# Attention in a projection-bound encoder layer: both units of a pair turned together, two pairs late, every second tick empty

**Trace summary.** How to read it: one execution, slowest core, us unless ns; L and a number is a source line. 1 busy time by engine, 2 the same in 40 slices (tenths; PEclk the granted TensorE clock), 3 DMA queues, 4 the chain that set the end, 5 groups by cost and what they waited for, 6 DMA issues and landing times.

```text
span 1084.7 us, 16521 instructions
## 1 busy us (share of the span) xinstructions
PE 1063.7 (98%) x5964; PEld 945.6 (87%) x5964; DVE 658.6 (61%) x1047; ACT 527.2 (49%) x1015; POOL 511.0 (47%) x258
## 2 busy tenths in 40 slices
PE   9999999999999999999999899999999999999996
PEld 8877788888889999999888888989898989899895
DVE  6556544554544335321724887877868687787776
ACT  6626555555655312221406754637363644546364
POOL 5512011020203321440914497767786777776773
PEclk9999999999999999999999999999999999999999
DMA  9520010202001211120520231312121221313102
GB/s 301 193 67 13 19 61 1 79 1 78 1 21 60 82 40 59 39 97 11 214 107 1 78 98 59 98 58 77 66 70 58 68 86 39 106 49 97 58 19 116
DMA packets 53494, 77.10 MB, mean 71 GB/s; under 512 B 5696, under 2 KB 32704, under 8 KB 53440
## 3 DMA queue, kind: packets, MB, share of 16 engines
q1 hardware_dynamic: 51216, 72.61, 20.4%
q10 hardware_dynamic: 2224, 3.77, 0.9%
HBM read 73.17 MB, written 3.19 MB: 70 GB/s over the span
## 4 chain that ended last, share of the span: by engine, by line
PE 91%; DVE 4%; issue 2%; POOL 2%; ACT 2%; DVEq 0%; ACTq 0%
PE unit_ps L969 13%; PE unit_ps L970 12%; PE unit_ps L971 12%; PE score_ps L1140 4%; PE score_ps L1139 4%; PE score_ps L1137 4%; PE out_ps L1113 3%; PE turn_ps L1089 3%; PE out_ps L1170 3%; PE out_ps L1172 3%; PE out_ps L1171 3%; PE turn_ps L1170 2%; PE turn_ps L1171 2%; PE turn_ps L1172 2%; PE unit_ps L1140 2%; PE unit_ps L1139 2%
## 5 line engine op out<-in xcount | busy, mean ns | idle before, releaser
L886 POOL TENSOR_TENSOR ring_lo<-ring_whole,ring_hi 128x512 fp32r<-128x512 f32 x108 | 142.5, 1343 | 363.0 <-ACT ring_hi L1278 362.6
L969 PE MATMUL unit_ps<-ring_hi,act_hi 128*128 128x512 f32 x336 | 144.0, 429 | 1.4 <-DVE act_lo L2153 1.4
L970 PE MATMUL unit_ps<-ring_lo,act_hi 128*128 128x512 f32 x336 | 132.1, 393 | 0.0
L971 PE MATMUL unit_ps<-ring_hi,act_lo 128*128 128x512 f32 x336 | 132.1, 393 | 0.0
L917 POOL TENSOR_TENSOR lo_B<-raw_B,w_hi 128x1024 fp32r<-128x1024 f32 x32 | 92.6, 2895 | 39.9 <-ACT w_hi L1287 31.9
L969 PEld LDWEIGHTS unit_ps<-ring_hi,act_hi 128*128 128x128 f32 x336 | 75.2, 224 | 16.6 <-issue 7.0
L969 PE MATMUL unit_ps<-act_hi,ring_hi 128*128 128x384 f32 x256 | 87.0, 340 | 0.4 <-DVE mix_part L2085 0.3
L971 PE MATMUL unit_ps<-act_hi,ring_lo 128*128 128x384 f32 x256 | 85.7, 335 | 0.0
L970 PE MATMUL unit_ps<-act_lo,ring_hi 128*128 128x384 f32 x256 | 85.6, 334 | 0.0
L971 PEld LDWEIGHTS unit_ps<-ring_hi,act_lo 128*128 128x128 f32 x336 | 75.2, 224 | 9.7
L970 PEld LDWEIGHTS unit_ps<-ring_lo,act_hi 128*128 128x128 f32 x336 | 76.1, 226 | 7.8
(11 more groups left out here) (312 smaller groups left out, 2975.6 us busy)
## 6 DMA issues: line engine op xcount, KB each, us to landing
raw_A<-in_w_up SPq DMA_DIRECT2D x32, 512.0 KB, 4.5
raw_B<-in_w_down SPq DMA_DIRECT2D x32, 512.0 KB, 3.2
ring_whole<-in_w_in SPq DMA_DIRECT2D x48, 256.0 KB, 4.8
ring_whole<-in_w_in SPq DMA_DIRECT2D x64, 128.0 KB, 2.7
ring_whole<-in_w_out SPq DMA_DIRECT2D x16, 256.0 KB, 4.0
xT<-in_x_turned SPq DMA_DIRECT2D x16, 192.0 KB, 3.9
x_in<-in_x_prompt SPq DMA_DIRECT2D x4, 512.0 KB, 7.7
ring_whole<-in_w_a_out SPq DMA_DIRECT2D x16, 128.0 KB, 3.1
```

The source lines that it names most:

```text
L886: pool.tensor_tensor(ring_lo[:, slot, :], ring_whole[:, slot, :], ring_hi[:, slot, :].bitcast(F32), ALU.subtract).then_inc(lo_cut, 1)
L969: pe.matmul(out, sta[0], mov[0], start=first, stop=False)
L970: pe.matmul(out, sta[0], mov[1], start=False, stop=False)
L971: return pe.matmul(out, sta[1], mov[0], start=False, stop=last)
```

**Old kernel.**

| what | value |
|---|---|
| time, median of 3 runs | 1088.2 us (1088.15 to 1088.63) |
| profiled execution, its own time | 1086.47 us |
| its span in the trace | 1084.7 us |
| PE busy | 1063.7 us (98%) |
| DVE, ACT, POOL busy | 658.6, 527.2, 511.0 us (61%, 49%, 47%) |
| PE in the chain that ended last | 91% of the span |
| granted PE clock | 0.998 of full speed |

**Reference program.**

```
h = rmsnorm(x);  z = h @ w_in            # q, k, v of branches A and B, gates ga, gb
ya = softmax(q_A k_A^T / 8) v_A @ w_a_out   # 8 heads of 64 on 2 key heads, whole sequence
yb = three groups of 4 heads (band of 129 keys; every 4th; every 16th key),
     each softmax(...) v, joined by the softmax denominators, @ w_b_out
x = x + (sigmoid(ga) * ya + sigmoid(gb) * yb) @ w_out
y = rmsnorm(x + relu(rmsnorm(x) @ w_up)^2 @ w_down)
```

**Change tried.** Ticks are numbered from 0. Before, the tick i turned unit i - 2, an even tick also made the scores and the softmax of pair (i, i + 1), and an odd or even tick made the values of the pair that ends in i - 3. Now an odd tick does nothing. An even tick turns units i - 4 and i - 3, makes the values of pair (i - 6, i - 5), and then the scores and the softmax of pair (i, i + 1). The last tick comes two later. The buffers are as before (four of probabilities, three of transposed ones, two banks each).

```diff
             paired = i < len(units) and i % 2 == 0
-            early = paired and i and units[i - 1][0] != "A"
-            if early:
-                steps.append(("scores_pair", i))
-            if 0 <= i - 2 < len(units):
-                steps.append(("turn_p", i - 2))
-            if paired and not early:
-                steps.append(("scores_pair", i))
+            if i % 2 == 0:
+                steps.extend(("turn_p", u) for u in (i - 4, i - 3) if 0 <= u < len(units))
+            if i % 2 == 0:
+                steps.extend(("pv", u) for u in (i - 6, i - 5) if 0 <= u < len(units))
             if paired:
-                steps.extend([("softmax", i), ("softmax", i + 1)])
-            if 0 <= i - 3 < len(units):
-                steps.append(("pv", i - 3))
+                steps.extend([("scores_pair", i), ("softmax", i), ("softmax", i + 1)])
             if paired and units[i][0] == "A":
                 steps.extend([("divide", i), ("divide", i + 1)])
             state["tick"] += 1
...
-        if classes or state["tick"] < len(units) + 3:
+        if classes or state["tick"] < len(units) + 5:
             attend(1)
             return
```

**Effect.** Run time went up by 1.5%.

The changed kernel took 1105.57 us (median of 4 runs, 1101.81 to 1106.23), the kernel before 1088.18 us: ratio 1.0151, 95% interval 1.0136 to 1.0166. It is 17.4 us slower. The profiled run is the shortest of the four (1101.81 us, span 1100.0 us, mean granted clock 0.995); the other three have spans of 1103.7 to 1104.4 us and clocks of 0.990 to 0.992, against 0.998 in the profiled run of before.

The account below looks back on a forecast made before the run. PE was taken to bound the kernel, busy for all 60 us from 200 to 260 us. The terms summed as 1088.2 + 12 (bank waits) - 3 (fewer breaks) = 1097 us, range 1086 to 1103.

Parts of the forecast that it names:

- which wait, and how long one is: Second turn behind a turn of keys waits for its bank: about 2 us with two weight chunks, about 1 us without.
- the term of 12 us for the waits: Turns of keys on even ticks, about eight, six with chunks: 14 us of PE bank waits, taken as 12.
- the 3 us for fewer breaks: Projection in odd ticks: some 23 breaks by transposes vanish, about 0.12 us each, 2.5 to 3 us gained.
- 0 for the new order: Even ticks, turn, values, scores instead of turn, scores, values: still four switches, so 0, plus or minus 3 us.
- The way to the other side: ACT copies keys in time or chunks are seldom there: waits under 2 us, 1084 us; faster by over 0.2%: 0.14.

**Why the prediction was right in its cause and wrong in its size.**

**The main cause of the measured outcome** is the wait for a transpose bank: with both units of a pair turned back to back, the second turn needs the bank that a turn of keys just before still holds, and ACT copies that bank out last. PE's waits for these copies went from 1.4 us (twice) to 15.8 us (twelve times). With the second turn moved behind the scores in such ticks, and all else as in the changed kernel, 0.2 us of them were left and the kernel took 1080.16 us instead of 1105.57 us. With the pairing alone put into the kernel before, it took 1110.29 us.

**Right: which wait, and how long one is.** The forecast said that PE (TensorE) would stand about 2 us behind a turn of keys where ACT (ScalarE) first rounds two weight chunks, about 1 us where it does not, some eight times on even ticks. Those eight waits are 0.86 to 2.12 us long. With the keys' copy put ahead of the two roundings (1.04 us from the start of the first to that of the copy, in the kernel before) the wait followed was 0.86 us instead of 1.90 us and the kernel took 1090.67 us.

**Wrong: the term of 12 us for the waits.** This is the step that failed first. It was worked out as 14 us for eight turns of keys that stand right before an even tick, and then cut to 12. The eight are in fact 12.2 us together, close to it. But four more come from turns of keys that stand before an odd, now empty, tick, one third of a projection unit ahead, which the forecast left out: 0.52, 1.05, 0.37 and 1.76 us, 3.7 us in all. One of them on PE's timeline in the changed kernel:

```profile
244.39 0.60 PE L1216 MATMUL turn_ps<-ident,tok 128*128 128x128 f32 x4
247.66 0.41 PE L1084 MATMUL turn_ps<-ident,probs 128*128 128x128 f32 x2 [1.05 <-ACT qkT_c L1511]
```

This turn of keys stands 1.84 us before the first turn of the next tick, and its bank was still not free for the second, because ACT was busy with exponentials until 245.52 us and had the projection's copy and two roundings to do first. Each wait also takes about 0.16 us more than its idle time, start to start: 12 x 0.16 = 1.9 us. Together that is 15.8 + 1.9 = 17.7 us, 16.0 us more than the 1.4 + 0.3 us of the kernel before, instead of 12.

**Missing: the clock.** The sum had no term for it. In the changed kernel's trace PE waits 2.12 us before 301.1 us, and from 301.0 to 304.0 us the granted clock is 0.50 of full speed, 1.2 GHz; the window of 300 to 305 us (0.66) loses 5 x 0.34 = 1.7 us of full speed, an upper bound, as PE stands for a part of it. A second stretch, at 624 us, loses about as much by the clock (4 x 0.34 + 4 x 0.08). It lies far behind attention and follows a wait of 2.16 us that is no part of the change: every kernel here has it, the kernel before too. The clock fell behind it in the changed kernel and with the keys copied first (near 616 us), and did not fall in the traces of the other three kernels. On PE's timeline, the wait before the first stretch, and the other one, in the kernel before and then in the changed one:

```profile
301.12 0.66 PE L1084 MATMUL turn_ps<-ident,probs 128*128 128x128 f32 x2 [2.12 <-ACT qkT_c L1511]
609.84 0.63 PE L1208 MATMUL turn_ps<-ident,xn 128*128 128x128 f32 x4 [2.16 <-DVE a_lo_B L1655]
623.98 0.63 PE L1203 MATMUL turn_ps<-ident,xn 128*128 128x128 f32 x4 [2.16 <-DVE a_lo_B L1650]
```

Waits of 1.90 and 2.01 us elsewhere in the changed kernel's trace were followed by no such stretch either. So the length of a wait alone does not settle whether the clock falls, and what does is not shown. The other three runs of the changed kernel are 3.7 to 4.4 us above the profiled one, with mean clocks of 0.990 to 0.992 instead of 0.995; that more such stretches make this difference is likely, but not shown, as only the one run has a trace. The Trainium skill, page "TensorE: Matmul & The Clock Gate", section "A second HAM failure mode: psum-queue depth-cycling", tells of a kernel in which TensorE idles briefly between groups of matmuls while it cycles through banks, and the clock swings between its two levels; the trace here agrees in kind, with 2.12 us of idle ahead of 3 us at 1.2 GHz.

**Wrong: the 3 us for fewer breaks, with 0 for the new order.** The forecast gave 3 us of gain to fewer breaks in the projection and nothing to values before scores. Without the waits the schedule was 7.5 us faster than before. In the profiled runs the span fell from 1084.7 to 1077.4 us: 6.0 us of it less PE busy time (1063.7 to 1057.7), the rest fewer waits. Of the 6.0 us, the first of the three matmuls of each chunk of the projection, which is the one that stands behind a break, gives 3.8. These are PE's groups from 80 to 415 us (busy us, mean ns), before:

```profile
L969 PE MATMUL unit_ps<-ring_hi,act_hi 128*128 128x512 f32 x184 | 83.7, 455 | 0.0
```

with the second turn moved behind the scores:

```profile
L971 PE MATMUL unit_ps<-ring_hi,act_hi 128*128 128x512 f32 x184 | 79.9, 434 | 0.0
```

and in the changed kernel:

```profile
L964 PE MATMUL unit_ps<-ring_hi,act_hi 128*128 128x512 f32 x185 | 80.7, 436 | 0.0
```

Read from start to next start, over the same instructions in each kernel and without idle time, the projection's matmuls of 512 columns take 142.8 us before, 137.8 us with the second turn moved and 138.2 us in the changed kernel, while all transposes of attention (probabilities, queries and keys) together go from 40.8 us only to 40.5 us with the second turn moved. So the changed kernel has nearly the same gain, and the waits hide it. Of these projection matmuls 67 stand right behind other work in the kernel before and 45 in both others; such a one takes about 0.39 us to the next start instead of 0.23. By an estimate from these, 22 fewer breaks are 22 x 0.16 = 3.5 us, about what the forecast gave them. What was mis-sized is then the 0 for the rest, some 4 us: over 1 us is fewer waits, and how much of the remainder is the order of values and scores, and how much the placing of the second turn, was not separated.

**The sum that the runs show.** Before to changed: 7.5 us gained, 25.4 us lost. Of the profiled runs' 22.6 us between the changed kernel (span 1100.0) and the one with the second turn moved (1077.4), 15.6 are idle time less in these waits, 1.9 their edges and at most 3.4 the two stretches at half clock; 1.7 us or more stay unexplained. The second stretch cost less than its share of the 3.4: from the same instruction behind attention to the end the changed kernel took 1.1 us more than the kernel before (658.3 and 657.1 us). The forecast of 1097 us (1086 to 1103) had the direction and the mechanism and was 8.6 us too low: its losses were about 13 us too small and its gain about 4.5 us too small, so that the two errors made up for each other in part.

**The way to the other side** named in the forecast, waits under 2 us in all and 1084 us, did not come about in this schedule, as the waits were 15.8 us. It did with the second turn moved: 0.2 us of waits, 1080.16 us.

**What to carry to other kernels.**

When two uses of a rotating pair of banks are put back to back, look at who used the banks just before: the second use takes the bank that was filled one use earlier, and what counts is where its copy stands in the copying engine's order, more than how long the copy takes (0.59 us here, for a wait of 1.90 us). The cure is in the order: put work that needs no such bank between the two uses (25.4 us here), or move the copy ahead of work that can wait (14.9 us); both figures hold more than the waits, which fell by 15.6 and 8.1 us, the clock above all. The Trainium skill, page "Perfetto Trace Analysis", section "Matmuls", advises to rotate independent groups of matmuls through different banks so that the emptying of one overlaps with the next; the trace agrees, and adds that rotation over two banks hides a copy only if the work in between is longer than everything that the copying engine does first (here 2.79 us from the start of the turn of keys to the end of its copy).

**What the runs showed of the hardware that was not expected.**

Idle time of about 2 us on TensorE can cost more than itself, but does not always. After 2.59 us of waiting (in the kernel before with the pairing alone) matmuls first ran at full speed, 0.23 us apart, and about 1 us later for some 3 us at 0.43 us apart, the granted clock at 0.50 from 107 to 110 us, that is 1.2 GHz; then the clock rose again. In the same trace 1.96 us of waiting was followed by such a stretch and 2.12 us was not; a wait of 2.16 us that all five kernels share was followed by one in two of them. The mean clock of the runs goes the same way as the waits: 0.996 to 0.998 in the kernel before, 0.990 to 0.995 in the changed one, 0.993 to 0.996 with the pairing alone, and 0.996 to 0.998 again with the second turn moved and with the keys copied first.
